# A four-layer transformer pass on one core: the weight slabs of the modulation get other places in the stream

**Profiler page.** One profiled execution on the slowest core, in us unless ns is written; L12 is line 12 of the kernel. 1 busy time (PEld: TensorE's weight loads), 2 busy tenths in 40 slices (PEclk: granted clock), 3 DMA queues, 4 the chain that ended last, 5 costly groups with the idle time before them and its releaser, 6 DMA issues.

```text
span 2806.9 us, 39803 instructions
## 1 busy us (share of the span) xinstructions
PE 2619.5 (93%) x15308; PEld 2096.4 (75%) x15308; DVE 1558.6 (56%) x2545; ACT 1153.8 (41%) x2008; POOL 150.4 (5%) x164
## 2 busy tenths in 40 slices
PE   5989999999888998899999999999997999997997
PEld 3855778888657998588875557688884889675997
DVE  2376465542486874467735863533324775674554
ACT  2355354432455664422245423422222524633543
POOL 3000100001001000040000001000000300000000
PEclk9999999999999999899999999999998999998999
DMA  7258223223254556432222222122235424446554
GB/s 256 91 196 280 87 75 97 97 88 98 90 179 165 172 170 182 145 98 90 90 84 94 80 82 87 60 97 95 89 95 179 151 89 137 154 135 209 163 175 143
DMA packets 108745, 360.87 MB, mean 129 GB/s; under 512 B 12544, under 2 KB 14592, under 8 KB 108480
## 3 DMA queue, kind: packets, MB, share of 16 engines
q1 hardware_dynamic: 106592, 351.86, 38.7%
q0 software_dynamic: 2016, 7.12, 0.8%
HBM read 357.88 MB, written 1.05 MB: 128 GB/s over the span
## 4 chain that ended last, share of the span: by engine, by line
PE 84%; DVE 8%; ACT 3%; DMA 3%; issue 1%; POOL 0%; SPq 0%; POOLq 0%; DVEq 0%; ACTq 0%
PE bank L539 23%; PE bank L540 23%; PE bank L541 23%; PE bank L543 3%; DMA ring<-in_w_mod 3%; PE bank L610 2%; PE bank L658 2%; PE bank L679 2%; PE bank L586 2%; PE bank L668 2%; DVE smax L1439 2%; DVE rstd L1390 1%; DVE w_low L1296 1%; PE bank L619 1%; ACT w_high L886 1%
## 5 line engine op out<-in xcount | busy, mean ns | idle before, releaser
L539 PE MATMUL bank<-h_high,w_high 128*128 128x512 f32 (+1 forms) x2720 | 951.7, 350 | 55.6 <-DVE w_low L1296 29.8
L1296 DVE TENSOR_TENSOR w_low<-ring,w_high 128x1024 fp32r<-128x1024 f32 (+1 forms) x500 | 581.6, 1165 | 657.0 <-ACT w_high L886 655.8
L540 PE MATMUL bank<-h_low,w_high 128*128 128x512 f32 (+1 forms) x2720 | 938.5, 345 | 0.0
L541 PE MATMUL bank<-h_high,w_low 128*128 128x512 f32 (+1 forms) x2720 | 938.2, 345 | 0.0
L539 PEld LDWEIGHTS bank<-h_high,w_high 128*128 128x128 f32 x2720 | 520.2, 191 | 129.7 <-issue 33.7
L886 ACT CAST w_high<-ring 128x1024 fp32r<-128x1024 f32 (+1 forms) x500 | 488.3, 979 | 292.4 <-DMA ring<-in_w_down 161.5
L541 PEld LDWEIGHTS bank<-h_high,w_low 128*128 128x128 f32 x2720 | 520.2, 191 | 61.0
L540 PEld LDWEIGHTS bank<-h_low,w_high 128*128 128x128 f32 x2720 | 520.5, 191 | 59.5 <-issue 0.7
L539 PE MATMUL bank<-f_high,w_high 128*128 128x256 f32 (+1 forms) x704 | 236.9, 337 | 1.8 <-DVE w_low L1296 1.8
L540 PE MATMUL bank<-f_low,w_high 128*128 128x256 f32 (+1 forms) x704 | 236.5, 336 | 0.0
L541 PE MATMUL bank<-f_high,w_low 128*128 128x256 f32 (+1 forms) x704 | 236.5, 336 | 0.0
(11 more groups left out here) (185 smaller groups left out, 2694.9 us busy)
## 6 DMA issues: line engine op xcount, KB each, us to landing
ring<-in_w_mod SPq DMA_DIRECT2D x192, 512.0 KB, 4.5
ring<-in_w_up SPq DMA_DIRECT2D x176, 512.0 KB, 3.7
ring<-in_w_down SPq DMA_DIRECT2D x64, 384.0 KB, 3.1
ring<-in_w_gate SPq DMA_DIRECT2D x48, 512.0 KB, 3.6
ring<-in_w_down SPq DMA_DIRECT2D x64, 320.0 KB, 2.9
ring<-in_w_mix SPq DMA_DIRECT2D x16, 512.0 KB, 4.3
ring<-in_w_glu SPq DMA_DIRECT2D x16, 512.0 KB, 4.3
ring<-in_w_q SPq DMA_DIRECT2D x16, 512.0 KB, 3.6
```

Source lines behind the costliest of these rows:

```text
L539: pe.matmul(out, wh[:, cols], high, start=first, stop=False)
L540: pe.matmul(out, wh[:, cols], low, start=False, stop=False)
L541: ins = pe.matmul(out, wl[:, cols], high, start=False, stop=last)
L1296: v.tensor_tensor(wl[:, cols], raw[:, cols], wh[:, cols].bitcast(F32), ALU.subtract).then_inc(low_ready, 1)
```

**Starting point.**

| what | value |
|---|---|
| time, median of 3 runs | 2812.06 us (2809.63 to 2816.36) |
| the profiled execution: time, span | 2808.71 us, 2806.9 us |
| TensorE matmul busy | 2619.5 us, 93% |
| VectorE busy | 1558.6 us, 56% |
| ScalarE busy | 1153.8 us, 41% |
| DMA moved | 360.87 MB, mean 129 GB/s |
| modulation slabs (192 of 512 KB): matmuls of L586 | 123.4 us busy |
| granted TensorE clock, mean | 0.975 |
| chain that ended last | PE 84%, VectorE 8%, ScalarE 3%, DMA 3% |

**Task.**

```python
# first block, layer l (0: global and neighbourhood attention, 1: window attention)
m_lat = [m[:, None, :] for m in jnp.split(jax.nn.silu(c) @ ada_w[l] + ada_b[l], 6, axis=-1)]
m_ctx = jnp.split(jax.nn.silu(c_ctx) @ ada_w[l] + ada_b[l], 6, axis=-1)
h_lat = modulate(x_lat, m_lat[0], m_lat[1])          # x * (1 + scale) + shift
...
x_lat = layer_norm(DN_ALPHA * x_lat + m_lat[2] * y_lat, ln_g[l, 0], ln_b[l, 0])
f_lat = conv_ffn(modulate(x_lat, m_lat[3], m_lat[4]), ffn_w_up[l], ffn_conv_w[l], ffn_conv_b[l], ffn_w_down[l])
x_lat = layer_norm(DN_ALPHA * x_lat + m_lat[5] * f_lat, ln_g[l, 1], ln_b[l, 1])
...
# second block, layer l (convolution, differential attention and pooling, merged by gates)
mod = jax.nn.silu(c) @ w_mod[l] + b_mod[l]
sh1, sc1, gt1, sh2, sc2, gt2 = jnp.split(mod[:, None, :], N_MOD, axis=-1)
h = rms_norm_2(xl, g_pre_mix[l]) * (1.0 + sc1) + sh1
...
xl = xl + gt1 * rms_norm_2(y, g_post_mix[l])
h = rms_norm_2(xl, g_pre_ffn[l]) * (1.0 + sc2) + sh2
xl = xl + gt2 * rms_norm_2(swiglu(h, w_ffn_in[l], w_ffn_out[l]), g_post_ffn[l])
```

**Patch.** The number of parts and the sums stay the same; the places change.

| where | parts before | parts after |
|---|---|---|
| opening | 1 | 1 |
| beside `global`, `near`, `window` | 2 each | 1 each |
| beside `diff_0`, `diff_1` | 1 each | 1 each |
| norm before `up1_0`, `od_k`, `up1_1`, `up2_0` | 0 | 1 each |
| norm before `glu_0`, `glu_1` | 1 each | 1 each |
| norm before `up2_1` | 1 | 0 |

In the four norms that get a part its slabs replace the dummy matmuls, and the next linear's first two slabs are halved within the norm's modulation (`begin`) instead of at the end of the linear before. In the norms before `glu_1` and `up2_1` the part is no longer one that the norm itself uses; the norm before `up2_1` runs dummy matmuls instead. Beside an attention the 16 slabs lie over all units but the last three, the rows are copied two units before the end, turned ahead of the last unit's values and stored ahead of the last unit's output, and TensorE waits for the store only later. For the norms the turn comes after the linear that follows.

```diff
+GAP_PARTS = {"up1_0": (1, 1, 0), "od_k": (1, 1, 1), "up1_1": (2, 0, 0), "glu_0": (2, 0, 1), "up2_0": (2, 1, 0),
+             "glu_1": (2, 1, 1)}
...
             modulation(1, 0, 1, 2)
-            modulation(1, 1, 0, 1)
...
             modulation(1, 1, 2)
-            modulation(2, 0, 0)
         plan.append(Linear(f"mix1_{l}", 8, [8], n, "scalar"))
+        modulation(*GAP_PARTS[f"up1_{l}"])
         plan += [Linear(f"up1_{l}", 2 * FC, [8], n, "vector"), Linear(f"down1_{l}", 8, DOWN, n, "scalar")]
-        if l == 1:
-            modulation(2, 0, 1)
+        modulation(*GAP_PARTS["od_k" if l == 0 else "glu_0"])
...
-        BESIDE = {"global": ("1_0_1", "1_0_2"), "near": ("1_1_0", "1_1_1"), "window": ("1_1_2", "2_0_0"),
-                  "diff_0": ("2_0_2",), "diff_1": ("2_1_1",)}
...
+        BESIDE = {"global": "1_0_1", "near": "1_0_2", "window": "1_1_2", "diff_0": "2_0_2", "diff_1": "2_1_2"}
+        BETWEEN = {name: "_".join(str(i) for i in part) for name, part in GAP_PARTS.items()}
...
+        def slabs_by(name, u):
+
+            return min(16, u * 16 // (len(ATT[name]) - 3))
...
# TensorE, attend
-                    for k in range(u * slabs // len(units), (u + 1) * slabs // len(units)):
-                        if k == 16:
-
-                            pe.wait_ge(rows_copied, n["rows"] + 1)
-                        mod_slab(beside[k // 16], k % 16)
+                    if u == 0 and pending:
+                        stored()
+                    for k in range(slabs_by(name, u), slabs_by(name, u + 1)):
+                        mod_slab(part, k)
                     turn(u)
                     if u:
                         values(u - 1)
+                mod_turn(part)
                 values(len(units) - 1)
-                if len(beside) == 2:
-                    pe.wait_ge(rows_copied, n["rows"] + 2)
-                    for part in beside:
-                        mod_turn(part)
-                        stored()
...
# TensorE, norms
-            def layer_norm(w, name=None):
-
-                for k in range(3 if name else 0):
-                    mod_slab(name, k)
-                if not name:
-                    keep_busy(BUSY[w][0])
+            def layer_norm(w, name):
+
+                mod_rows(name, range(5))
                 stat(lambda c: HS[:, 0, 0:w], 1, w, presum, 2)
-                if name:
-                    mod_slab(name, 3)
-                else:
-                    keep_busy(BUSY[w][1])
+                mod_rows(name, range(5, 6))
                 stat(lambda c: O[:, c, 0:w], KC, w, sq_ready, 3)
-                if not name:
-                    keep_busy(BUSY[w][2])
...
+                stored()
                 linear(f"mix1_{l}", lambda kc, at: (OH[:, kc, 0:w], OH[:, 8 + kc, 0:w]), arriving=coming())
-                layer_norm(w)
+                layer_norm(w, BETWEEN[f"up1_{l}"])
+                mod_rows(BETWEEN[f"up1_{l}"], range(6, 16))
                 linear(f"up1_{l}", of_h(w), arriving=coming())
+                mod_turn(BETWEEN[f"up1_{l}"])
                 linear(f"down1_{l}", of_f(w), arriving=(hid_ready, n["hid"]))
                 n["hid"] += FC
+                stored()
+                layer_norm(w, BETWEEN["od_k" if l == 0 else "glu_0"])
                 if l == 0:
-                    layer_norm(w)
-                else:
-                    layer_norm(w, "2_0_1")
+                    mod_rows(BETWEEN["od_k"], range(6, 16))
...
                 stat(lambda c: QK[:, 8 + c, :], KC, TOK, sq_ready, 3)
-                if l == 0:
-                    mod_rows("2_0_1", range(4, 16))
-                else:
-                    mod_rows("2_1_0", range(12, 16))
-                    mod_turn("2_1_0")
-                    stored()
+                mod_rows(BETWEEN[f"glu_{l}"], range(6 if l == 0 else 12, 16))
                 linear(f"glu_{l}", of_h(w), arriving=coming())
-                if l == 0:
-                    mod_turn("2_0_1")
+                mod_turn(BETWEEN[f"glu_{l}"])
...
# TensorE, norms before up2
-                if l == 1:
-                    for k in range(3):
-                        mod_slab("2_1_2", k)
                 if l == 0:
+                    mod_rows(BETWEEN["up2_0"], range(4))
+                else:
                     keep_busy(BUSY[w][0])
                 stat(lambda c: QK[:, 8, 0:w], 1, w, presum, 3)
-                if l == 1:
-                    for k in range(3, 12):
-                        mod_slab("2_1_2", k)
+                if l == 0:
+                    mod_rows(BETWEEN["up2_0"], range(4, 10))
                 else:
                     keep_busy(BUSY[w][3])
                 stat(lambda c: QK[:, 8 + c, 0:w], KC, w, sq_ready, 3)
                 if l == 0:
+                    mod_rows(BETWEEN["up2_0"], range(10, 16))
+                else:
                     keep_busy(BUSY[w][2])
-                if l == 1:
-                    mod_rows("2_1_2", range(12, 16))
-                    mod_turn("2_1_2")
                 linear(f"up2_{l}", of_h(w), arriving=coming())
-                if l == 1:
-                    stored()
+                if l == 0:
+                    mod_turn(BETWEEN["up2_0"])
...
# ScalarE and VectorE: the norms that get a part open the next linear's halving themselves
-                layer_norm(0, l, w, (l, l, 1, 24, ns, False))
+                layer_norm(0, l, w, (l, l, 1, 24, ns, False, L))
+                mod_copy(BETWEEN[f"up1_{l}"])
...
-                if l == 1:
-                    mod_store("2_1_2")
-                modulate(l, 2 + l, 1, 24, ns, True, L if l == 1 else None)
+                modulate(l, 2 + l, 1, 24, ns, True, L if l == 0 else None)
```

More of the change, by code:

```diff
@@ L126, in plan_linears @@
                  Linear(f"group_{l}", 4, [1], n, "scalar", halved=False)]
-        modulation(2, l, 2 - l)
+        modulation(2, l, 2)
         plan += [
@@ L130, in plan_linears @@
                  Linear(f"merge_{l}", 8, [8], n, "vector"), Linear(f"out_{l}", 8, [8], n, "scalar")]
-        if l == 1:
-            modulation(2, 1, 2)
+        if l == 0:
+            modulation(*GAP_PARTS["up2_0"])
         plan += [Linear(f"up2_{l}", 2 * FC, [8], n, ("scalar", "vector")),
@@ L135, in plan_linears @@
         if l == 0:
-            modulation(2, 1, 0)
+            modulation(*GAP_PARTS["glu_1"])
     slab, emptied, last, half = 0, {"scalar": 0, "vector": 0}, {0: None, 1: None}, 0
@@ L443, in build @@
         AHEAD = 2
[L447 to L453, removed]
-        BESIDE = {"global": ("1_0_1", "1_0_2"), "near": ("1_1_0", "1_1_1"), "window": ("1_1_2", "2_0_0"),
-                  "diff_0": ("2_0_2",), "diff_1": ("2_1_1",)}
-        def columns_bank(name):
-            return bank[6 if MODS[name][0] == 1 else MODS[name][0]]
+        BESIDE = {"global": "1_0_1", "near": "1_0_2", "window": "1_1_2", "diff_0": "2_0_2", "diff_1": "2_1_2"}
+        BETWEEN = {name: "_".join(str(i) for i in part) for name, part in GAP_PARTS.items()}
+        MODS = {part: (6, SC[:, 7, :]) for part in ["1_0_0"] + list(BETWEEN.values())}
+        for name in ("global", "near", "window"):
+            MODS[BESIDE[name]] = (0, SC[:, 6, :])
+        for name in ("diff_0", "diff_1"):
+            MODS[BESIDE[name]] = (1, TMP[:, 1, :])
+        def slabs_by(name, u):
+            return min(16, u * 16 // (len(ATT[name]) - 3))
         CHUNKS = {"global": (4, 0), "near": (4, 4), "window": (2, 0), "diff_0": (4, 0), "diff_1": (2, 0)}
@@ L599, in mod_turn @@
                 pe.wait_ge(rows_copied, n["rows"])
-                out = columns_bank(name)[:, 0:32].rearrange("p (a t s) -> p a t s", a=8, t=2)
+                out = bank[b][:, 0:32].rearrange("p (a t s) -> p a t s", a=8, t=2)
                 for t in range(2):
@@ L643, in values_by_token, with attend @@
                 value_turn(spaces[(LIN[name].groups - 1) % 2], at + LIN[name].groups)
-            def attend(name):
-                units, beside = ATT[name], BESIDE[name]
+            def attend(name, pending=False):
+                units, part = ATT[name], BESIDE[name]
                 diff = units[0]["diff"]
@@ L650, in attend @@
                 banks, probt = (DIFF_SCORES, PROBT) if diff else (PAIR_SCORES, PAIR_PROBT)
-                slabs = 16 * len(beside)
                 j0, u0, t0 = n["sub"], n["unit"], n["turned"]
@@ L772, in _ @@
                     pe.wait_ge(bias_ready, 8)
-                    attend("near")
+                    attend("near", pending=True)
                 else:
@@ L776, in _ @@
                     values_by_token("od_v", VALUES1)
+                    mod_turn(BETWEEN["od_k"])
                     linear("od_q", of_h(S))
+                    stored()
                     for j in range(9):
@@ L839, in _ @@
                        extra=lambda g: head_sum((g + 1) // 2) if g % 2 and g < 15 else None)
-                mod_turn(BESIDE[f"diff_{l}"][0])
-                stored()
```

(57 more changed lines are left out.)

**After the run.** Change in run time: +0.65%.

The changed kernel takes 2831.49 us (median of 5 runs, 2828.12 to 2836.09) against 2812.06 us before: a ratio of 1.0065, 95% interval 1.005 to 1.008. The forecast was 2798.5 us; the change is slower, by 0.65%.

What follows compares the result with a forecast made beforehand. TensorE was taken to set the pace beside the first two attentions, busy 114.9 of 127 us. Gains and losses summed to -17.5 us; with 4 us taken back for the clock, about 2798.5 us, range 2778 to 2822.

Steps and rivals of the forecast that it cites:

- The first two attentions give about 23 us: First two attentions: 32 slabs 17 us, waits 13 us, counted as 20 after give-back; no turning and storing, 3 us.
- The window attention gives 7 us: Window attention: it loses 16 slabs, 8 us of TensorE's time, of which 7 us may show.
- The norms that get a part cost 9.5, 8.5, 15 and 2.5 us, and give 5 us back in the linears' openings: Norms before up1_0, od_k, up1_1, up2_0: added slab loads cost these times; opening groups run faster, 5 us back.
- glu_0 stays as it is: Norm before glu_0: no change in time.
- up2_1 gives 16 us, glu_1 gives 2: Norm before up2_1 drops its slabs, 34.5 to about 18 us; in glu_1 copy, turn and store leave the path.
- 4 us for a lower clock: Whole kernel: 4 us taken back from the gain, for a lower clock after longer waits.
- The strongest way to slower: Latency-held attentions give 10 us instead of 30, norms gaining slabs take 38 us each: 2825 us; chance of slower 0.20.

**Why the prediction was wrong.**

The main cause of the measured outcome is one move: the part that left the window attention for the norm before up1_1. There it added 18.4 us (13.05 to 31.48 us from linear to linear), and the attention that it left became 1.1 us shorter (87.39 to 86.29). With this part alone put back, the kernel took 2812.00 us against 2812.06 before the change, ratio 0.9999 (0.9987 to 1.001): the change without it is neutral, and with it 2831.49 us. In the attention VectorE sets the pace, so the part's work on TensorE was nearly free there; in the norm the part's loads, and behind them those of the next linear's first two slabs, lie on the path.

The sum missed by more than this. The forecast was 13.5 us less than before, and the profiled spans differ by 23.1 us the other way. Of these 37 us the norms that get a part hold 12.9, the openings of their linears 8.1, the window attention about 6, the norm before glu_0 4.5, and the first two attentions about 4; smaller terms, and the 4 us that the sum set apart for the clock, make up the rest.

Step by step:

- **The first two attentions give about 23 us (20 for slabs and waits, 3 for turning and storing in the three attentions): the size nearly right, one of its two sources wrong.** They gave 18.6 us, and with two parts put back beside them they took 19.3 us back. TensorE was the busiest engine there (119.7 of 135.4 us), and its busy time fell by 16.2 us, close to the 17 us that were forecast for 32 slabs. But the two pieces of 6.80 and 6.53 us in the chain, counted as 13 us of waits, are loads during which TensorE went on with other work: it stood idle for slabs 1.7 us in all, and its whole idle time fell by only 2.4 us. That 20 us and not 30 were forecast hid this, by luck. At the end, 3.4 us of waits for storing went, and 3.1 us of waiting for the next linear's slab to be halved came in their place.
- **The window attention gives 7 us: wrong, a step that failed.** It gave 1.1 us. It was costed by TensorE's 0.53 us for a slab, as in the first two. But VectorE, which adds masks and takes maxima of 512 columns in every unit there, was busy 34.1 of 36 us before, beside TensorE with 34.5. Two engines were at their limit there; the change took 3.4 us from TensorE and left VectorE at 33.8. The 32 maxima kept their pace (61.8 and 61.1 us), and with the mask additions left out they went down to 54.6 us, where TensorE set the pace. The end of the attention got 2.0 us shorter, but its start 1.6 us longer, at a granted clock of 0.66 instead of 1.00.
- **The norms that get a part cost 9.5, 8.5, 15 and 2.5 us, and give 5 us back in the linears' openings: the mechanism right, the terms too small, and the openings of the wrong sign; this is where most of the sum failed.** They cost 13.05 (up1_0), 9.14 (od_k), 18.43 (up1_1) and 7.82 us (up2_0), and the openings gave nothing back: those four linears came out 3.0 us longer together. Their first 10 us ran at a granted clock of 0.71 to 0.75 against 0.83 to 1.00 before, and behind the norm before up1_1 the first 24 products took 5.30 us instead of 3.87. The norms were sized by bytes over GB/s less a few early slabs, as 32 us for the wide ones and 29 us for the one before up1_1; they took 35.42, 31.50 and 31.48 us. The loss of 8.5 us before od_k does not follow from 32 and 22.5 us, which give 9.5. In the trace the loads don't run through: TensorE takes its instructions in order, so the statistic of the mean stands behind five slabs (before up1_1 it began 5.5 us after the linear's end instead of 1.9), and while the statistics run no slab is used up, so the full ring stops loading: around the end of the statistics before up1_1, DMA's busy share was 0.13 over 4.3 us. After the statistics 10 slabs are left, and behind them the linear's first two, which are loaded and halved last: 17.3 us from the end of the statistics to the first product, against 5.7 before.
- **glu_0 stays as it is: wrong by 4.5 us.** It holds one part before and after, but with five slabs instead of three ahead of the statistic of the mean. The load of a slab there holds 6.19 us of the chain, where one of 3.90 us stood before, and the first statistic over all chunks began 10.1 us after the linear's end instead of 4.6.
- **up2_1 gives 16 us, glu_1 gives 2: nearly right**, 13.2 and 0.85 us. The norm before up2_1 came down to 18.57 us, as forecast (18), but from 31.77 us between the linears; the 34.5 us of the forecast were a longer cut.
- **4 us for a lower clock: of the right order, as far as the runs show.** The granted clock in the norm before up1_1 was 0.70 and its statistic of 16 matmuls took 5.64 us instead of 3.73. With one dummy matmul behind every slab the clock there was 1.00 and the statistic 3.45 us, yet the stretch took 30.45 us instead of 31.48, since TensorE only waited longer for the slabs. The five longer norms became 3.6 us shorter together and the whole kernel went to 2825.73 us, with the dummies' own time contained in both.

Loads are most of what those norms waited for: where each slab of these parts brought 128 KB instead of 512 with TensorE's work and order kept, the kernel took 2795.91 us in its one run, 35.6 us less, and the five longer norms gave back 33.8 of the 52.9 us, the share of a higher clock (0.977 instead of 0.963) contained. Of the 11.7 us that remained before up1_1, 7.7 us are the load and halving of the linear's own first two slabs, which come behind the part in the stream even then. The remainder in the other norms was not taken apart further.

The Trainium skill, in "DMA: Bandwidth & Descriptors", section "Where 436 GB/s comes from", gives about 435 GB/s as the ceiling of a core's DMA fabric. By that page the 18 slabs (9.44 MB) would take at least 21.7 us, an estimate. The traces stay below that ceiling and agree that such a part cannot fit into a norm of 13 us: the loads ran at 367 GB/s over 35 us at the opening of the kernel before, and at 305 GB/s on average over the last 17.2 us of the norm before up1_1.

The sum then reads: 52.9 us more in five norms, 33.8 us less in attentions, up2_1 and glu_1, and some 4 us in linears and around the later attentions, 23.1 us between the two profiled spans. The strongest way to slower that the prediction named, attentions that give 10 us and norms of 38 us each, came near the measured time with its 2825 us by luck. By its own terms (20 us less from the attentions, some 22 us more in three norms) it would be about 2840 us, and neither half held: the attentions gave 19.7 us, and the three norms took 31.5 to 35.4 us.

**What to carry to other kernels.**

To price a stream of loads that is moved into a gap of the busiest engine, count every slab up to and with the first ones of the next stage, subtract only what the buffers hold when the gap begins, and add the time in which the buffers stay full because the engine that uses them has other work first in its order. Before crediting work taken from one engine, look at the second busiest in that very stretch: at 34.5 and 34.1 of 36 us there was almost nothing to win, while 119.7 against 87.9 of 135 us gave nearly all. Read a load in the chain of waits beside the engine's own idle time: two loads of 6.5 to 6.8 us stood in the chain of a stage in which TensorE idled for slabs 1.7 us in all. The window attention hid a second part's loads, at a DMA share of 0.67, for 1.1 us; a short norm did not hide them.

**What the runs showed of the hardware.**

In the last 17 us of the norm before up1_1, by windows, the loads ran at 305 GB/s with the DMA engines 0.84 busy, against 257 GB/s and 0.75 beside the first attentions before, and TensorE's granted clock was 0.65 while it did little but wait for slabs:

```profile
907.90:913.60 5.70, 5.70 (x22) 4.43 (x24) 0.76 (x3) 2.50 (x6) 0.00 (x0) 0.65 0.50 191
910.20:914.50 4.30, 4.30 (x32) 3.02 (x34) 0.34 (x1) 0.68 (x2) 0.00 (x0) 0.80 0.13 51
913.60:930.80 17.20, 7.61 (x80) 1.40 (x73) 8.26 (x15) 6.72 (x13) 0.00 (x0) 0.65 0.84 305
```

The first line is the statistic, with TensorE busy throughout: its mean clock is 0.65 too, after the waits ahead of it, and it takes 5.64 us, against 3.73 us before and 3.45 us at a clock of 1.00. So a wait for slabs is paid a second time in the work behind it. The second line is a piece around its end: the four buffers stay full until TensorE uses the next slab at 913.5 us, and hardly anything is loaded. The Trainium skill, in "TensorE: Matmul & The Clock Gate", section "What's actually happening", has the array's clock at one of two levels, 1.2 GHz after idling and 2.4 GHz when busy; the trace agrees, as its granted clock is 0.5 or 1.0 at every moment, and a share of 0.65 over a stretch is a mix of the two. With one dummy matmul of about 0.5 us for each slab the clock in the norm before up1_1 was 1.00 and the kernel took 2825.73 us. With two it took 2836.70 us, no less than the 2831.49 us without any, and a slab with its dummies took 1.61 us on the path.
